# A mixture-of-experts loop: weights once into a ring, rows added onto the output by a scatter

## The chip, the cores and the metric

One NeuronCore of one Trainium2 chip runs one launch of the kernel. The metric is device time in microseconds. Engines are named as in the profile: PE (TensorE, matmuls; PEld its weight loads), DVE (VectorE), ACT (ScalarE), POOL (GpSimd), SP (SyncE, which here only issues transfers).

## The reference

One transformer-like block, all in float32, for 2048 tokens of width 1024: a modulated norm and an input projection, three mixers (short convolution, a state-space scan, windowed attention), an output projection with a residual, giving `h_mid`. The part that the change touches is the mixture of experts behind it:

```python
scores = sigmoid(t @ router_w)                     # t: 2048 x 1024, 32 experts
_, idx = top_k(scores + router_bias, 4)
wts = sel / sum(sel) * 2.5                         # sel: the scores at idx
hidden = silu(t @ w_exp_gate[e]) * (t @ w_exp_up[e]) * gates[e]     # 1024 -> 128
y = sum_e hidden @ w_exp_down[e]                   # 128 -> 1024
y = y + (silu(t @ w_sh_gate) * (t @ w_sh_up)) @ w_sh_down
out = h_mid + g2 * y
```

Each token goes to 4 of 32 experts, so there are 8192 pairs of token and expert.

## The kernel before

The block is written engine by engine with semaphores; each engine has its own list of instructions, and what stands behind a wait on an engine waits too. Everything up to the router is left as it is. The pairs are sorted by expert on the chip and cut into tiles of 128 pairs of one expert each. The number of tiles is fixed at `NT` = 95, enough for any routing; the tiles behind the last pair hold padding, and so do the unused rows of an expert's last tile.

Ahead of the loop DVE works out the tables: the rank of each expert among a token's four, the slot of each pair (`slot_f`), the token of each slot (`tok_idx`, through one-hot products on PE, `tokens`, L1983) and the expert of each tile as row numbers of its weights (`w_idx`, L1485 to L1491). PE makes the shared expert's products (`shared_in`, `shared_down`), and ACT copies them into `y` in SBUF (L926).

The loop (16 turns of 6 tiles, the last of 5, with hardware loops) does for tile n:

- POOL (`fetch`, L671) gathers the 128 token rows of tile n+1 from `x2_d` in memory (`gather_x`, L663, 512 KB, three buffers) and, once tile n-3's down product is done, the weights for tile n (`gather_w`, L668, 1.5 MB for every tile, three buffers `wx`). Both are indirect transfers on POOL's queue.
- PE turns the rows (`turn_rows`, L2022, 8 transposes), runs `down` for tile n-2 (L2031, two products of 512 columns) and `gate_and_up` for tile n-1 (L2042, 16 products of 128 columns).
- ACT and DVE each scale and shift half of the turned rows out of PSUM (L935, L1505); ACT applies silu (L943), DVE multiplies (`product`) and takes `down`'s result out of PSUM times `g2` into `yo` (`send`, L1515).
- SP stores `yo` as 128 rows of `pair_d` (L530), and once a turn loads one tile of `h_mid` from `h_d`; DVE makes `g2 * y + h_mid` of one tile of tokens a turn (`add_base`).

Behind the loop POOL waits for all stores, then for each of 16 tiles of tokens copies four columns of slot numbers (L722) and gathers the four rows of each token from `pair_d` (`gather_rows`, L731, 64 gathers of 512 KB). DVE adds each, times its gate, onto `y` (L1561), and SP stores the tile into `out` (L539).

## Time and profile before

| | |
|---|---|
| median of 3 runs | 2115.12 us (2113.86 to 2115.47) |
| profiled execution | 2112.36 us, span 2110.6 us |
| PE busy | 1852.1 us, 88% of the span |
| DVE, ACT, POOL busy | 1073.1, 534.3, 560.1 us |
| mean granted clock of PE | 0.942 |
| transfers | 402.04 MB, mean 190 GB/s |
| POOL's queue | 241.98 MB |

The span is the time from the first to the last instruction of the one execution that was profiled. A busy engine need not be at its best; a group's mean duration is that of one instruction, and since matmuls overlap, the total of a group divided by its count is less than the mean. A transfer's landing time is counted from its issue on the engine. A releaser named behind idle time is the event that came last.

### The profile page before, as it was taken

The page shows a single profiled execution, that of the slowest core. Times are in us where ns is not written, and L with a number is a line of the kernel's source. Part 1 is how long each engine was busy: PE and PEld are TensorE (multiplying, and loading weights), DVE is VectorE, ACT ScalarE, POOL GpSimd, SP SyncE. Part 2 cuts the span into 40 slices and gives each one's busy share as a digit, 9 for nine tenths or more (in the row PEclk, how much of TensorE's full clock was granted, in tenths as well). Part 3 has the DMA queues.
Part 4 walks back from the last instruction along what each step waited for, and adds up shares of the span by engine and source line. Part 5 has one row for each costly group of instructions (what it writes and reads, how often), then busy time and mean ns, then how long its engine had stood idle before and what let it go on. Part 6 is the DMA issues. An engine that isn't in the chain of part 4 may idle for free.

```text
span 2110.6 us, 29523 instructions
## 1 busy us (share of the span) xinstructions
PE 1852.1 (88%) x10889; PEld 1299.5 (62%) x10890; DVE 1073.1 (51%) x1980; ACT 534.3 (25%) x1274; POOL 560.1 (27%) x831
## 2 busy tenths in 40 slices
PE   6489999999979999989999999999999999999400
PEld 1367777677756666656455554578777778888300
DVE  8943443333257788963212125655445454554476
ACT  1101111110025566641112121422222222222100
POOL 5600000000024556530000000233333333333385
PEclk9599999999989999999999989999999999999855
DMA  8531101100052320031223130499999999999798
GB/s 306 200 82 28 28 28 28 28 8 8 6 186 100 137 66 18 25 117 65 84 76 120 60 137 3 150 371 418 417 418 408 411 419 424 426 425 423 280 367 320
DMA packets 115864, 402.04 MB, mean 190 GB/s; under 512 B 26688, under 2 KB 40000, under 8 KB 102976
## 3 DMA queue, kind: packets, MB, share of 16 engines
q0 software_dynamic: 39152, 241.98, 28.7%
q1 hardware_dynamic: 72400, 156.76, 20.2%
q10 hardware_dynamic: 4224, 2.10, 0.3%
q8 instruction: 59, 0.97, 0.2%
q14 instruction: 29, 0.24, 0.0%
HBM read 313.50 MB, written 87.29 MB: 190 GB/s over the span
## 4 chain that ended last, share of the span: by engine, by line
PE 72%; DMA 11%; DVE 9%; POOL 3%; issue 3%; ACT 2%; POOLq 0%; DVEq 0%; SPq 0%; ACTq 0%
PE banks L2042 11%; PE banks L1919 11%; PE banks L1615 11%; DMA arena<-in_w_exp,w_cur 9%; PE banks L2031 5%; PE banks L1704 5%; DVE arena L968 4%; PE banks L1792 3%; PE banks L1805 3%; PE banks L1711 3%; PE banks L1969 3%; PE banks L2022 3%; POOL arena L731 2%; PE banks L1943 2%; DVE arena L1140 1%
## 5 line engine op out<-in xcount | busy, mean ns | idle before, releaser
L2042 PEld LDWEIGHTS banks<-arena 128*128 128x128 f32 x3040 | 350.2, 192 | 76.5 <-issue 41.4
L2042 PE MATMUL banks<-arena 128*128 128x128 f32 x3040 | 358.2, 276 | 17.2 <-DMA arena<-in_w_exp,w_cur 16.0
L968 DVE TENSOR_TENSOR arena<-banks,arena 128x512 f32<-128x512 f32 (+1 forms) x243 | 153.9, 664 | 290.3 <-PE banks L1919 181.0
L968 DVE TENSOR_TENSOR arena<-arena 128x256 f32<-128x256 f32 (+13 forms) x415 | 292.2, 731 | 14.7 <-PE banks L1987 3.9
L1615 PE MATMUL banks<-arena 128*128 128x256 f32 x1056 | 236.4, 385 | 2.3 <-DVE arena L1140 2.3
L1919 PE MATMUL banks<-arena 128*128 128x512 f32 x512 | 230.9, 607 | 0.0
L1615 PEld LDWEIGHTS banks<-arena 128*128 128x128 f32 x1056 | 203.1, 193 | 31.4 <-DVE arena L1140 3.0
L935 ACT ACTIVATE arena<-banks,mod,scale 128x128 f32<-128x128 f32 x380 | 142.8, 456 | 182.8 <-PE banks L2022 182.8
L2031 PE MATMUL banks<-arena 128*128 128x512 f32 x380 | 179.1, 594 | 0.9 <-DVE arena L968 0.9
L1919 PEld LDWEIGHTS banks<-arena 128*128 128x128 f32 x512 | 97.7, 195 | 113.9 <-issue 113.9
L968 DVE TENSOR_TENSOR arena<-arena,banks 128x128 f32<-128x128 f32 (+1 forms) x111 | 29.8, 269 | 262.9 <-issue 214.1
L1505 DVE TENSOR_SCALAR arena<-banks,scale,mod 128x128 f32<-128x128 f32 x380 | 129.6, 403 | 49.3 <-PE banks L2022 49.1
L590 POOL DMA_DIRECT2D arena<-drvT_d x16 | 9.3, 583 | 522.2 <-PE banks L1659 522.2
L632 POOL TENSOR_SCALAR arena<-arena,rden 128x640 f32<-128x640 f32 (+1 forms) x128 | 98.5, 785 | 138.8 <-DVE rden L1306 138.8
L1704 PE MATMUL banks<-arena 128*128 128x512 f32 x256 | 112.5, 592 | 0.0
L1315 DVE TENSOR_REDUCE mx<-banks 128x2 f32<-128x1280 f32 (+1 forms) x64 | 93.2, 1456 | 35.9 <-PE banks L1778 35.1
L832 ACT ACTIVATE arena<-banks,negm 128x640 f32<-128x640 f32 (+1 forms) x128 | 99.5, 778 | 43.7 <-DVE negm L1318 43.7
L845 ACT ACTIVATE arena<-banks 128x512 f32<-128x512 f32 x140 | 83.7, 598 | 95.6 <-PE banks L1792 85.5
L668 POOL DMA_INDIRECT arena<-in_w_exp,w_cur x95 | 94.3, 992 | 50.4 <-issue 49.3
L1792 PE MATMUL banks<-ident,arena 128*128 128x128 f32 x624 | 98.2, 280 | 9.4 <-ACT arena L845 7.7
L1561 DVE SCALAR_TENSOR_TENSOR arena<-arena 128x1024 f32 x64 | 82.5, 1289 | 44.1 <-DMA arena<-pair_d,slot_cur 36.9
L659 POOL COPY w_cur<-arena 128x1 uint32 (+1 forms) x95 | 18.0, 190 | 313.5 <-PE banks L2031 313.2
(241 smaller groups left out, 2474.8 us busy)
## 6 DMA issues: line engine op xcount, KB each, us to landing
pair_d<-arena SPq DMA_DIRECT2D x95, 512.0 KB, 8.0
arena<-in_w_mod SPq DMA_DIRECT2D x12, 2048.0 KB, 8.1
arena<-in_x SPq DMA_DIRECT2D x16, 1024.0 KB, 5.7
h_d<-arena SPq DMA_DIRECT2D x8, 1024.0 KB, 5.3
x_d<-arena SPq DMA_DIRECT2D x8, 1024.0 KB, 4.0
arena<-h_d SPq DMA_DIRECT2D x16, 512.0 KB, 10.5
out<-arena SPq DMA_DIRECT2D x16, 512.0 KB, 6.2
arena<-in_w_in SPq DMA_DIRECT2D x2, 3072.0 KB, 15.8
```

The costliest lines, as they stand in the source:

```text
L632: ins = pool.tensor_scalar(p, p, rden[:, g % 2, j:j + 1], 1.0, ALU.mult, ALU.mult)
L668: pool.indirect_dma_start(wx[i].rearrange("p a b -> p (a b)"), None, a["w_exp"], bass.IndirectOffsetOnAxis(ap=w_cur[s % STEPS][:, :], axis ...
L832: act.activation(Pb[g % 3][:, h, 0:n], lines[:, at:at + n], ACT.Exp, bias=negm[:, g % 2, h:h + 1], scale=SCALE, accum_out=rs[:, g % 2, h:h ...
L935: ins = act.activation(xT[:, s % 2, k], PS[0][:, k * P:(k + 1) * P], ACT.Identity, scale=scale2[:, k:k + 1], bias=mod2[:, k:k + 1])
L968: return dve.tensor_tensor(o, x, z, op)
L1505: ins = dve.tensor_scalar(xT[:, s % 2, 4 + k], PS[1][:, k * P:(k + 1) * P], scale2[:, 4 + k:5 + k], mod2[:, 4 + k:5 + k], ALU.mult, ALU.add)
L1615: mm = pe.matmul(bank, w_in[:, k, col:col + P], xnT[:, b % 2, k], start=(k == 0), stop=(k == KD - 1))
L1704: mm = pe.matmul(PS[5][:, :], xnT[:, b % 2, k, t * P:(t + 1) * P], w_in[:, k, COL_Q:COL_Q + 512], start=(k == 0), stop=(k == KD - 1))
L1792: mm = pe.transpose(PS[6][:, h * P:(h + 1) * P], Pb[g % 3][:, 2 * ab + kv, at:at + P], ident[:, :])
L1919: mm = pe.matmul(PS[r], mixT[:, k, (TPB * pp + t) * P:(TPB * pp + t + 1) * P], w_out[:, k, half], start=(k == 0), stop=(k == KD - 1))
L2031: pe.matmul(PS[2 + h], hx[:, s % 2], wx[s % 3][:, 2, h * 512:(h + 1) * 512], start=True, stop=True)\
L2042: mm = pe.matmul(PS[4 + 2 * m + s % 2][:, 0:P], wx[s % 3][:, m, k * EF:(k + 1) * EF], xT[:, s % 2, k], start=(k == 0), stop=(k == KD - 1))
```

## The change

- `w_exp` is loaded one expert at a time by SP with plain transfers, each expert once, into a ring of four places of 3 x 1024 columns. SP issues the load of expert e+4 once PE has finished the last tile of expert e; it learns the number from a table (`used_w`) by loading a register from SBUF. When an expert has landed, SP counts `w_ready` up.
- PE finds a tile's place in the ring by loading a register from a table (`ring_at`), and the count to wait for from another (`need_w`): two loads in `gate_and_up`, one in `down`. The matmuls' addresses are made from the register. All engines' loops over the tiles are unrolled.
- Gate and up are one pass of 8 products: the turned tokens are the weights of the array, and 2 x 128 columns of the ring are streamed. The hidden rows then have tokens on the partitions, so PE turns them once more (`turn_h`), and ACT copies them out (`turned_h`).
- The rows of `x2_d` are 1056 wide: behind a token's 1024 values stand its 32 gates. POOL picks the gate of the tile's expert out of the gathered rows (`take_gate`, a register load and a copy), and `send` multiplies by it.
- `h_mid` is stored straight into `out`. POOL adds the shared expert's products onto `out` with four accumulating transfers of 2 MB (`add_shared`), `g2` having been multiplied into the shared down weights. Each tile's rows are then added onto `out` by an indirect accumulating transfer (`scatter`); padding rows have an index past the bound and are dropped. A scatter waits until the one before it has landed. `pair_d`, `h_d` and everything behind the loop are gone. `yo` has eight buffers.
- A padding slot gathers one of 128 cleared rows behind the tokens' rows.

The core of the diff:

```diff
@@ sync engine @@
-            def serve_turn(it):
...
+            def load_expert(e):
+                sp.dma_start(ring[:, (e % RING) * 3 * D:(e % RING + 1) * 3 * D], a["w_exp"][e * P:(e + 1) * P, :])\
+                    .then_inc(ring_in[e % RING], 16)
+
+            def announce(e):
+                sp.wait_ge(ring_in[e % RING], 16 * (e // RING + 1))
+                sp.sem_inc(w_ready, 1)
...
+            for e in range(RING):
+                load_expert(e)
+            for e in range(RING - 1):
+                announce(e)
+            sp.wait_ge(idx_done, 1)
+            for e in range(NR - RING):
+                announce(e + RING - 1)
+                last = sp.value_load(used_w[0:1, e:e + 1], min_val=2, max_val=2 * NT)
+                sp.wait_ge(yd_ps, last)
+                load_expert(e + RING)
+            announce(NR - 1)
+
+            sp.wait_ge(scattered, 16 * NT)
@@ gpsimd @@
+            pool.wait_ge(wglu_wsh_in, 32)
+            pool.tensor_tensor(wsh[:, 2], wsh[:, 2], g2bc, ALU.mult).then_inc(shared_scaled, 1)
...
+            def add_shared(b):
+
+                pool.wait_ge(ysh_out, 8 * (b + 1))
+                pool.dma_start(out[b * TW:(b + 1) * TW, :].rearrange("(t p) d -> p t d", p=P), y[:, 4 * b:4 * b + 4],
+                               accum_op=ALU.add).then_inc(shared_added, 16)
+
+            pool.wait_ge(h_stored, 16 * NPP)
+            for b in range(TB - 1):
+                add_shared(b)
...
+            def gather(n):
+                if n >= 3:
+                    pool.wait_ge(xt_ps, 2 * (n - 2))
+                    pool.wait_ge(gate_done, n - 2)
+                pool.indirect_dma_start(xg[:, n % 3], None, x2_d,
+                                        bass.IndirectOffsetOnAxis(ap=tok_cur[n % 4][:, :], axis=0)).then_inc(xg_in[n % 3], 16)
+
+            def take_gate(n):
+
+                e = pool.value_load(exp_col[0:1, n:n + 1], min_val=0, max_val=NR - 1)
+                pool.wait_ge(xg_in[n % 3], 16 * (n // 3 + 1))
+                if n >= 4:
+                    pool.wait_ge(yo_done, 2 * (n - 3))
+                pool.tensor_copy(gate[:, n % 4:n % 4 + 1], xg[:, n % 3, bass.ds(e + D, 1)]).then_inc(gate_done, 1)
+
+            def scatter(n):
+
+                pool.wait_ge(yo_done, 2 * (n + 1))
+                if n >= 1:
+                    pool.wait_ge(scattered, 16 * n)
+                link(pool.tensor_copy(row_cur[n % 2][:, :], tok_idx[:, n:n + 1]))
+                pool.indirect_dma_start(out, bass.IndirectOffsetOnAxis(ap=row_cur[n % 2][:, :], axis=0), yo[:, n % HOLD],
+                                        None, bounds_check=SEQ - 1, oob_is_err=False, compute_op=ALU.add).then_inc(scattered, 16)
...
+            for n in range(2):
+                take_tok(n)
+            gather(0)
+            add_shared(TB - 1)
+            for n in range(NT + 3):
+                if n + 2 < NT:
+                    take_tok(n + 2)
+                if n + 1 < NT:
+                    gather(n + 1)
+                if n < NT:
+                    take_gate(n)
+                if n == 3:
+                    pool.wait_ge(shared_added, 16 * TB)
+                if n >= 3:
+                    scatter(n - 3)
@@ vector @@
+            def send(n):
+                dve.wait_ge(gate_done, n + 1)
+                if n >= HOLD:
+                    dve.wait_ge(scattered, 16 * (n - HOLD + 1))
...
+                    dve.scalar_tensor_tensor(out=yo[:, n % HOLD, half], in0=PS[2 + h], scalar=gate[:, n % 4:n % 4 + 1],
+                                             in1=g2bc[:, half], op0=ALU.mult, op1=ALU.mult).then_inc(yo_done, 1)
@@ tensor @@
+            def turn_h(n):
+                pe.wait_ge(h_done, n + 1)
+                if n >= 2:
+                    pe.wait_ge(ht_out, n - 1)
+                pe.transpose(PS[6 + n % 2][:, 0:P], hx[:, n % 2], ident[:, :]).then_inc(ht_ps, 1)
+
+            def place(n):
+
+                return pe.value_load(ring_at[0:1, n:n + 1], min_val=0, max_val=(RING - 1) * 3 * D)
+
+            def gate_and_up(n):
+                need = pe.value_load(need_w[0:1, n:n + 1], min_val=1, max_val=NR)
+                at = place(n)
+                pe.wait_ge(w_ready, need)
+                pe.wait_ge(xt_act, n + 1)
+                pe.wait_ge(xt_dve, n + 1)
+                if n >= 2:
+                    pe.wait_ge(h_done, n - 1)
+                for k in range(KD):
+                    w = ring[:, bass.ds(at + k * EF, 2 * D)].rearrange("p (m c) -> p m c", c=D)[:, :, 0:EF]
+                    mm = pe.matmul(PS[4 + n % 2][:, 0:2 * EF], xT[:, n % 2, k], w, start=(k == 0), stop=(k == KD - 1))
+                mm.then_inc(gu_ps, 1)
+
+            def down(n):
+                at = place(n)
...
+                    pe.matmul(PS[2 + h], hT[:, n % 2], ring[:, bass.ds(at + 2 * D + h * 512, 512)], start=True, stop=True)\
+                        .then_inc(yd_ps, 1)
...
+            for n in range(NT + 2):
+                if n < NT:
+                    turn_rows(n)
+                if 0 <= n - 2:
+                    turn_h(n - 2)
+                if 0 <= n - 1 < NT:
+                    gate_and_up(n - 1)
+                if 0 <= n - 2:
+                    down(n - 2)
```

## Rows read from the trace of the kernel before

**Rows 1.** The page, busy tenths in 40 slices and GB/s moved

```profile
DMA  8531101100052320031223130499999999999798
GB/s 306 200 82 28 28 28 28 28 8 8 6 186 100 137 66 18 25 117 65 84 76 120 60 137 3 150 371 418 417 418 408 411 419 424 426 425 423 280 367 320
```

**Rows 2.** The stretches: busy us and instructions of each engine, clock, DMA share

```profile
1480.00:1660.00 180.00, 172.57 (x1201) 140.25 (x1199) 87.87 (x200) 49.58 (x139) 62.12 (x108) 1.00 1.01 415
...
1980.00:2111.00 131.00, 0.00 (x1) 0.00 (x0) 83.20 (x65) 0.00 (x0) 92.22 (x128) 0.52 0.88 324
```

**Rows 3.** Groups of instructions, 1340 to 2111 us: busy, mean ns | idle before, releaser

```profile
L2042 PE MATMUL banks<-arena 128*128 128x128 f32 x3040 | 358.2, 276 | 17.2 <-DMA arena<-in_w_exp,w_cur 16.0
...
L2031 PE MATMUL banks<-arena 128*128 128x512 f32 x380 | 179.1, 594 | 0.9 <-DVE arena L968 0.9
...
L2022 PE MATMUL banks<-ident,arena 128*128 128x128 f32 x760 | 98.6, 273 | 1.9 <-ACT arena L935 1.2 <-ACT arena L926 0.7
```

**Rows 4.** The chain that ended last: start us, us, what

```profile
1457.41 3.81 PE banks L2042 x32
...
1470.29 3.57 PE banks L2042 x32
...
1476.45 3.57 PE banks L2042 x32
...
1496.77 3.81 PE banks L2042 x32
```

**Rows 5.** The waits, 1364 to 1972 us: us in total, times, longest

```profile
POOL arena L668 <- issue: 49.3, 92, 0.7
...
PE banks L2042 <- DMA arena<-in_w_exp,w_cur: 16.0, 24, 1.5
```

**Rows 6.** The timeline ahead of the loop

```profile
1354.92 0.60 ACT L926 ACTIVATE arena<-banks 128x512 f32<-128x512 f32 x1 [0.26 <-PE banks L1980]
...
1357.67 0.96 POOL L663 DMA_INDIRECT arena<-x_d,tok_cur  x1 [0.15 <-POOL tok_cur L656]
...
1363.81 1.09 PE L2022 MATMUL banks<-ident,arena 128*128 128x128 f32 x8 [0.69 <-ACT arena L926]
```

**Rows 7.** The timeline behind the loop: start us, us, engine, line

```profile
1978.02 1.98 PE L2031 MATMUL banks<-arena 128*128 128x512 f32 x4 [0.44 <-DVE arena L968]
...
1983.58 1.14 POOL L722 COPY slot_cur<-arena 128x1 uint32<-128x1 uint32 x8 [21.35 <-DMA pair_d<-arena]
```

**Rows 8.** Groups of instructions, 1340 to 2111 us: the gathers of the tail

```profile
L731 POOL DMA_INDIRECT arena<-pair_d,slot_cur x64 | 69.4, 1085 | 17.6 <-issue 16.8 <-POOL slot_cur L722 0.5
```

**Rows 9.** Three lines that issue transfers: durations ns, and time to landing

```profile
L663 POOL DMA_INDIRECT arena<-x_d,tok_cur x95: 959/962/968, 1357.7 to 1950.3; - x95
DMA to landing us min/median/max: 4.3/12.3/14.1
...
L530 SPq DMA_DIRECT2D pair_d<-arena x95: 340/341/373, 1374.3 to 1980.8; - x95
DMA to landing us min/median/max: 2.6/8.0/9.9
...
L731 POOL DMA_INDIRECT arena<-pair_d,slot_cur x64: 933/965/1969, 1984.9 to 2093.2; - x64
DMA to landing us min/median/max: 4.4/6.8/9.1
```

**Rows 10.** The transfers' table: KB each, median us to landing

```profile
tab_d<-arena POOLq DMA_DIRECT2D x1, 2304.0 KB, 10.1
...
arena<-in_w_sh SPq DMA_DIRECT2D x1, 1536.0 KB, 7.1
arena<-in_w_exp,w_cur POOLq DMA_INDIRECT x95, 11.6
```

**Rows 11.** The page's groups, the drive products

```profile
L1615 PE MATMUL banks<-arena 128*128 128x256 f32 x1056 | 236.4, 385 | 2.3 <-DVE arena L1140 2.3
```

**Rows 12.** Groups of instructions, 1340 to 2111 us: POOL's copy of an index

```profile
L656 POOL COPY tok_cur<-arena 128x1 uint32 x84 | 16.1, 192 | 0.7
```

More of the change, by code:

```diff
@@ L197, in block_kernel @@
         y = cut(0, NTILE, D)
-        wx = [cut(20992 + 3 * D * i, 3, D) for i in range(3)]
-        xg = cut(30208, 3, D)
-        xT = cut(33280, 2, KD, P)
-        hb = cut(35328, D)
+        ring = cut(20992, RING * 3 * D)
+        xg = cut(33280, 3, XW)
+        xT = cut(36448, 2, KD, P)
+        yo = cut(38496, HOLD, D)
         slx = cut(16384, 2, P)
         hx = cut(16640, 2, P)
-        yo = cut(42496, 3, D)
-        gb = cut(20992, SETS * TOPK, D)
+        hT = cut(16896, 2, P)
+        gate = cut(17152, 4)
+        zero = cut(20480, 512)
         ident = sb("ident", [P, P])
@@ L1496, in _ @@
                                           op0=ALU.mult, op1=ALU.add))
-            dve.tensor_copy(tok_idx, tok_f[:, 0:NT]).then_inc(idx_done, 1)
-            def turned(it, s):
-                dve.wait_ge(xt_ps, it * (2 * STEPS) + 2 * (s + 1))
-                if not (first(it) and s < 2):
-                    dve.wait_ge(hu_ps, it * STEPS + (s - 1))
+            link(dve.tensor_scalar(pad, tok_f[:, 0:NT], 0.0, pad_row, ALU.is_equal, ALU.mult))
+            dve.scalar_tensor_tensor(out=tok_idx, in0=tok_f[:, 0:NT], scalar=-1.0, in1=pad, op0=ALU.add,
+                                     op1=ALU.add).then_inc(idx_done, 1)
@@ L1507, in turned, with product @@
                 ins.then_inc(xt_dve, 1)
-            def send(it, s):
-                if not (first(it) and s < 3):
-                    dve.wait_ge(yo_stored[s % 3], it * 32 + 16 * (s // 3))
+            def product(n):
+                dve.wait_ge(sl_out, n + 1)
+                if n >= 2:
+                    dve.wait_ge(ht_ps, n - 1)
+                tt(hx[:, n % 2], slx[:, n % 2], PS[4 + n % 2][:, EF:2 * EF], ALU.mult).then_inc(h_done, 1)
+            def send(n):
+                dve.wait_ge(gate_done, n + 1)
+                if n >= HOLD:
+                    dve.wait_ge(scattered, 16 * (n - HOLD + 1))
@@ L1524, in experts_step @@
-            def experts_step(it, s):
-                turned(it, s)
-                if not (first(it) and s < 2):
-                    send(it, s - 2)
-                if not (first(it) and s < 1):
-                    product(it, s - 1)
-            def add_base(it):
-                base = y[:, bass.ds(it, 1), :]
-                tt(base, base, g2bc.unsqueeze(1), ALU.mult).then_inc(base_mul, 1)
-                dve.wait_ge(base_mul, it + 1)
-                dve.wait_ge(hb_in, it * 16 + 16)
-                tt(base, base, hb.unsqueeze(1), ALU.add).then_inc(base_done, 1)
@@ L1555, in _ @@
[L1555 to L1564 removed]
+                    dve.wait_ge(yd_ps, 2 * n + h + 1)
@@ new lines, in send @@
+                    dve.scalar_tensor_tensor(out=yo[:, n % HOLD, half], in0=PS[2 + h], scalar=gate[:, n % 4:n % 4 + 1],
+                                             in1=g2bc[:, half], op0=ALU.mult, op1=ALU.mult).then_inc(yo_done, 1)
+            dve.wait_ge(ysh_out, 2 * NTILE)
+            dve.wait_ge(rows_ready, 64)
+            for n in range(NT + 2):
+                if n < NT:
+                    turned(n)
+                if 0 <= n - 1 < NT:
+                    product(n - 1)
+                if 0 <= n - 2:
+                    send(n - 2)
@@ L2046, in experts_step @@
-            def experts_step(it, s):
-                turn_rows(it, s)
-                if not (first(it) and s < 2):
-                    down(it, s - 2)
-                if not (first(it) and s < 1):
-                    gate_and_up(it, s - 1)
             pe.wait_ge(ysh_out, 2 * NTILE)
             pe.wait_ge(idx_done, 1)
-            for s in range(STEPS):
-                experts_step(0, s)
-            with pe.Fori(1, TURNS - 1) as it:
-                for s in range(STEPS):
-                    experts_step(it, s)
@@ L2060, in _ @@
[L2060 to L2064 removed]
+            for n in range(NT + 2):
+                if n < NT:
+                    turn_rows(n)
+                if 0 <= n - 2:
+                    turn_h(n - 2)
+                if 0 <= n - 1 < NT:
+                    gate_and_up(n - 1)
+                if 0 <= n - 2:
+                    down(n - 2)
```

316 lines of the change are left out of this document (98 added, 218 removed).

## The prediction

> **What bounds the kernel now.** I read the busy shares over time first. From about 1360 us on the transfer engines stand at nine tenths or more and move 408 to 426 GB/s, up to about 1980 us; then the rate falls to 280 to 370 GB/s [rows 1]. The table of stretches says the same in numbers: between 1480 and 1660 us TensorE is busy 172.6 of 180 us at full clock while the transfers' share is 1.01; between 1980 and 2111 us TensorE does nothing and POOL is busy 92 of 131 us [rows 2]. So there are two stretches that the change touches: the expert loop, and a tail in which the rows of the pairs are fetched back and summed.
>
> In the loop TensorE and the transfers are both near their limit, and the chain decides which one ends last. Each f32 product stands in the trace as two instructions, halves below. TensorE's work for one tile of 128 rows is 32 halves of 128 columns for gate and up (358.2/95 = 3.77 us on average), 4 halves of 512 columns for down (1.89 us) and 8 transposes (1.04 us) [rows 3], overlapping a little: a tile that waits for nothing takes 1476.45 - 1470.29 = 6.16 us, and a turn of six takes 1496.77 - 1457.41 = 39.36 us instead of 37.0 [rows 4]. Most of the rest is late weights: TensorE waited 16.0 us in 24 places for a weight gather [rows 5]. The loop is therefore bound by TensorE, with the transfers just behind; it runs from 1363.8 us [rows 6] to about 1980.0 us, 616 us. The tail is 130.6 us: its first copy on POOL starts at 1983.58 us [rows 7], and 64 gathers at 1.085 us each and the pauses between them pace it [rows 8].
>
> **The tail, removed.** No pair rows, no 64 gathers, no 64 additions, no 16 stores of the output. All 130.6 us go. What stands in its place is the last scatter: its rows leave PSUM, an index is copied, one issue (0.96 us) [rows 9] and a landing. The last 15 tiles hold padding only (worked out from the reference's inputs: the experts' counts give 80 tiles with rows, 48 of them full and 32 with 64 rows on average), so it writes nothing: about 5 us.
>
> **Weights, loaded once.** 95 x 1.5 MB become 32 x 1.5 MB, from SP. The 16 us of waits go, if the ring is early enough: an expert's load starts when the fourth expert before it is finished, and the three between hold at least 5 tiles, over 25 us, against 11.6 us for a weight gather in the full loop, issue to landing [rows 10]. I take no wait; the load's cost is its share of the transfer engines, below.
>
> **TensorE's step.** Gate and up in one pass of 256 columns halve the weight loads. The same shape in the drive products takes 236.4/1056 = 0.224 us a half [rows 11], half a 512-column half in down is 0.215 us without pauses; sixteen are 3.44 to 3.58 us, against 3.57 us in an unhindered step: I take 3.5. One transpose more is 0.13 us (an eighth of 1.04). That gives 6.2 us. New are three register loads from SBUF in TensorE's own stream per tile. Nothing of this kind is in the trace. Below, they cost nothing, since TensorE's queue holds transposes and matmuls at each place; above, I take 0.53 us each, the mean pause on POOL ahead of an instruction whose wait is worked out in registers (49.3/92) [rows 5], 1.6 us in all. The third stands behind 3.5 us of queued matmuls, the first two behind nine transposes worth 1.17 us, and I charge 0.5 us: **6.7 us**, bounds 6.2 and 7.8. What is queued behind them is everything of the tile. ScalarE gets one copy of 128 columns more, VectorE loses the additions of the base; both have slack, and the chain silu, product, transpose has down and eight transposes (2.8 us) to hide in.
>
> **The scatter, and POOL's order.** This is the new wait. POOL does not issue a scatter before the one before it has landed. Behind this wait in POOL's stream stands the gather of a later tile, and behind that TensorE: with the gather in the same stream, the eight output buffers don't help, and POOL's period becomes TensorE's. The period is the scatter's landing time, counted from its issue, plus the copy of the index (0.19 us) [rows 12] and two hand-overs of 0.1 to 0.15 us: 0.45 us. An accumulating transfer is not in the trace. Its bounds: 2.6 us, the quickest store of 512 KB, and 12.3 us, the median gather of the loop, behind a weight gather in its queue. A gather of 512 KB by POOL with quiet queues took 4.3 us (tail: 4.4) [rows 9]. A scatter that adds must read the old row too; at 419 GB/s [rows 2] 512 KB more are 1.25 us, giving 5.6. Beside it run the gather of a tile (0.54 MB) and a third of an expert's weights (0.5 MB); of their 2.5 us of transfer I let 0.8 fall on it: 6.4 us for a full tile, so a period of 6.85 us, and less than TensorE's 6.7 for a half-full or empty one. Mean of both: **6.8 us** a tile.
>
> Weighed against this: the trace has no row of an addition in flight, only the gather's 4.3 us. The Trainium skill (Collectives: The Full Stack, "The bandwidth ceiling: the fold count and why AG ≠ RS ≠ AR") says that an adding transfer isn't slow for the addition but for its two source reads, which go down the same ring, and so runs at half the rate of a copy. By it the sum is as I have it; were the addition as cheap as a copy, the landing would be 5.1 us, the tile TensorE's 6.7 us and the time 9 us less.
>
> **The start.** The products of the shared expert go out as four accumulating transfers of 2 MB, issued as ScalarE finishes each quarter; the third quarter ends at 1355.5 us [rows 6]. They are ahead of the first gathers in POOL's queue, and four experts' weights (6 MB) run beside them from about 1331 us, where the weight gathers start now too. A plain 2.25 MB transfer by POOL took 10.1 us, a load of 1.5 MB 7.1 us [rows 10]. With each accumulate counted twice, 6 + 12 MB stand ahead of gather 0 and 4 MB more ahead of gather 1: 22 MB at 419 GB/s from 1331 us on, with gaps, ends near 1387 us. Now tile 1 starts some 2.3 us behind tile 0, at about 1366 us. So **21 us** are lost; bounds 4 us (adds cost no more than copies) and 45 us. The extra table operations on VectorE and the scaling of the shared weights on POOL lie under TensorE's shared products; they cost nothing unless idx_done moves, and then about 1.5 us.
>
> **The sum.** Tile 1 at 1387, then 93 periods of 6.8 us (632), then from the last tile's transposes to the last product 15.7 us (a step of 6.7, a step without transposes of 5.4, and down of the last tile behind its silu, product and transpose, 3.6), and 6 us for the last scatter: 2041 us of span. The profiled execution took 2112.4 us around a span of 2110.6; the median of the runs is 2115.1, 4.5 above that span. I forecast 2041 + 4.5 = **2046 us**, -3.3%.
>
> **Rivals.**
> - **A: everything but TensorE is hidden.** Register loads fall under the queue, the scatter lands within 5.7 us. For it: the quiet gather's 4.3 us, and transfers that drop from about 2.6 to 2 MB a tile. Against it: the landing at 12.3 us of the same gather under load. With half of the start's loss, 1377 + 93 x 6.25 + 22 = 1980, so 1985 us. Chance 0.2.
> - **B: the scatter's landing paces the loop; slower.** Place: POOL's wait ahead of each scatter. 8.0 us (what a plain store of the same rows takes to land in the loop, median) [rows 9] give a period of 8.45 for the tiles with rows: 1387 + 78 x 8.45 + 15 x 6.7 + 22 = 2169, so 2173 us. It decides from a landing of 7.25 us: 78 x 7.7 + 100 + 1409 is the span of now. Against it: the queue is no longer full. Chance 0.18.
> - **C: all three register loads are bare; slower.** 6.2 + 1.6 = 7.8 us for all 95 tiles: 1387 + 93 x 7.8 + 22 = 2134, so 2139 us. It decides from 1.3 us a tile. Against it: the transposes queued ahead. Chance 0.06.
>   The Trainium skill (DMA: Bandwidth & Descriptors, "Latency and other measured facts") gives a register load a floor of about 600 ns and says that the compiler batches four to hide it; by that estimate a bare tile is 8.0 us and the time about 2157 us. No row shows it.
> - **D: the new parts cancel the gain**, within 0.2% (about what a measurement of this kernel can tell from no change). Chance 0.04.
>
> The forecast has 0.52. Faster is the forecast and A: 0.72; the same is D: 0.04; slower is B and C: 0.24. B and C have long upper ends (a landing of 10 us would give over 2300), so the range takes in A, C and the price given for B and no more: 1975 to 2175 us.
>
> **What would show it.** No TensorE gap of its own ahead of gate and up beyond 0.5 us: my step. Gaps of 1.5 us there, released by nothing: C. POOL waiting for its own scatter nearly each tile, and TensorE's transposes waiting for the gather of x: scatter-bound, and the landing time of the scatter tells by how much (6.4 us mine, 8 us B, under 5.7 us A). The 15 empty tiles should run at TensorE's step whatever the others do, which splits B from C. First tile: TensorE idle between 1364 and about 1385 us, waiting for a gather of x. The page should show some 100 MB less on POOL's queue. The forecast falls most easily if adding rows in memory is slower per row than two reads, since 78 periods multiply it.

## The result, and the profile after

| | before | changed |
|---|---|---|
| median | 2115.07 us | 2146.65 us (4 runs, 2134.17 to 2147.46) |
| profiled execution, span | 2110.6 us | 2144.6 us |
| PE busy | 1852.1 us | 1903.6 us |
| transfers | 402.04 MB | 247.70 MB |
| POOL's queue | 241.98 MB | 102.53 MB |

The changed kernel is slower: the ratio to the kernel before is 1.0136, 95% interval 1.0099 to 1.0174. The forecast was 2046 us, 101 us below; the direction was wrong, the time lies inside the range. Over a third of the traffic is gone and the tail of 130.6 us with it, and the time went up by 1.4%. Two single executions, one of 3921 us of the kernel before and one of 6633 us of the last kernel below, lie far outside all others and are left out here.

The page of the changed kernel, its busy shares over time and its groups (busy us, mean ns | idle time before, releaser):

```profile
DMA  8621100100053310031221320967777667767531
...
q0 software_dynamic: 32048, 102.53, 19.8%
...
DMA out<-arena,row_cur 20%; PE banks L1874 11%; PE banks L1570 11%; PE banks L1659 5%; PE banks L2002 4%; DVE arena L944 4%; DMA arena<-x_d,tok_cur 4%; PE banks L1747 3%; PE banks L1666 3%; PE banks L1760 3%; PE banks L1924 3%; PE banks L1898 2%; DVE arena L1116 1%; PE banks L2011 1%; PE banks L1937 1%
...
L2002 PE MATMUL banks<-arena 128*128 x1520 | 376.6, 404 | 34.5 <-issue 28.3
...
L1978 PE MATMUL banks<-ident,arena 128*128 128x128 f32 x760 | 109.4, 291 | 86.4 <-DMA arena<-x_d,tok_cur 86.4
...
L687 POOL DMA_INDIRECT out<-arena,row_cur x95 | 152.5, 1605 | 81.9 <-POOL row_cur L686 75.0
```

The transfer engines are no longer full in the loop (6 and 7 tenths where [rows 1] had nines), and still a transfer leads the chain that ended last: the scatter `out<-arena,row_cur`, 20% of the span. The wait for late weights is gone, and in its place PE waits for rows of x (86.4 us, 27.7 of them ahead of tiles 0 and 1). The stretches say the same (busy us and count of PE, PEld, DVE, ACT and POOL; granted clock, transfers' share, GB/s):

```profile
1370.00:1400.00 30.00, 3.09 (x14) 2.73 (x15) 1.37 (x4) 1.50 (x4) 4.48 (x9) 0.55 1.01 228
1480.00:1660.00 180.00, 155.57 (x653) 116.10 (x654) 70.86 (x159) 44.60 (x137) 70.82 (x112) 0.91 0.76 210
```

Between 1480 and 1660 us PE is busy 155.57 of 180 us where [rows 2] had 172.6, with the transfers at 0.76 instead of 1.01: neither is the limit. The waits between 1364 and 2145 us (us in total, times, longest):

```profile
POOL row_cur L686 <- DMA out<-arena,row_cur: 243.0, 73, 8.1
PE banks L1978 <- DMA arena<-x_d,tok_cur: 86.4, 29, 18.5
POOL out L687 <- POOL row_cur L686: 75.0, 89, 1.0
...
PE banks L2002 <- issue: 28.3, 48, 0.9
POOL arena L670 <- POOL tok_cur L664: 26.9, 94, 0.5
```

POOL waits for its own scatter in 73 of 95 tiles. What the loop repeats is best seen in the chain, one turn of which is (start us, us, what):

```profile
1937.20 6.25 DMA out<-arena,row_cur
1943.45 0.02 issue
1943.48 0.02 POOLq L685
1943.49 0.09 issue
1943.58 0.19 POOL row_cur L686
1943.77 0.02 issue
1943.80 0.03 POOLq L687
1943.83 0.60 issue
1944.43 0.04 POOLq L669
1944.47 0.13 issue
1944.60 6.03 DMA out<-arena,row_cur
```

A scatter takes 6.25 us from its issue to its landing. Then POOL sees the semaphore (0.13 us), copies the index (0.19 us), and another 0.83 us pass before the next scatter is issued, 0.60 us of them in one piece in which POOL waits for nothing. So a turn is 6.25 + 1.15 = 7.40 us, and nothing of it overlaps. Over the whole kernel, the scatter's, the gather's and the four shared additions' landings (min, median, max), in this order:

```profile
DMA to landing us min/median/max: 2.7/6.1/11.3
```

```profile
DMA to landing us min/median/max: 3.9/5.9/26.8
```

```profile
DMA to landing us min/median/max: 20.8/23.6/27.3
```

The start and the padding tiles, from the timeline of PE:

```profile
1387.73 1.94 PE L1978 MATMUL banks<-ident,arena 128*128 128x128 f32 x8 [18.48 <-DMA arena<-x_d,tok_cur]
1398.85 1.97 PE L1978 MATMUL banks<-ident,arena 128*128 128x128 f32 x8 [9.18 <-DMA arena<-x_d,tok_cur]
...
2064.35 1.04 PE L1978 MATMUL banks<-ident,arena 128*128 128x128 f32 x8
...
2070.50 1.04 PE L1978 MATMUL banks<-ident,arena 128*128 128x128 f32 x8
```

Tile 1 is turned at 1398.85 us. In the tiles of padding, whose scatters drop every row (landing 2.7 us at the least), a clean step of PE is 6.15 us, as fast as one before [rows 4]. The register loads don't show in it, and the ninth transpose (0.11 us) is made good by gate and up, which take 3.45 us instead of 3.57. With its pauses the mean step from tile 81 to tile 94 is 6.47 us. From tile 1 to tile 81 it is 636.8 us, 7.96 us a tile.

### The profile page after: what moved, and what is told of

Read it like the earlier page. It is cut to its first block, busy times and chain, and to the rows that moved or that the text cites. A ratio compares the mean times of both kernels' runs of the same rounds, so it can differ in the third digit from the quotient of the medians.

```text
span 2144.6 us, 27700 instructions
## 1 busy us (share of the span) xinstructions
PE 1903.6 (89%) x9465; PEld 1288.2 (60%) x9465; DVE 979.2 (46%) x1885; ACT 550.9 (26%) x1369; POOL 555.5 (26%) x802
## 2 busy tenths in 40 slices
DMA packets 97621, 247.70 MB, mean 115 GB/s; under 512 B 30417, under 2 KB 43729, under 8 KB 92753
## 3 DMA queue, kind: packets, MB, share of 16 engines
q0 software_dynamic: 32048, 102.53, 19.8%
## 4 chain that ended last, share of the span: by engine, by line
PE 58%; DMA 25%; DVE 9%; issue 4%; ACT 2%; POOL 1%; POOLq 0%; DVEq 0%; SPq 0%; ACTq 0%
DMA out<-arena,row_cur 20%; PE banks L1874 11%; PE banks L1570 11%; PE banks L1659 5%; PE banks L2002 4%; DVE arena L944 4%; DMA arena<-x_d,tok_cur 4%; PE banks L1747 3%; PE banks L1666 3%; PE banks L1760 3%; PE banks L1924 3%; PE banks L1898 2%; DVE arena L1116 1%; PE banks L2011 1%; PE banks L1937 1%
## 5 line engine op out<-in xcount | busy, mean ns | idle before, releaser
L2002 PE MATMUL banks<-arena 128*128 x1520 | 376.6, 404 | 34.5 <-issue 28.3
L2002 PEld LDWEIGHTS banks<-arena 128*128 128x128 f32 x1520 | 300.3, 203 | 91.8 <-issue 49.0
L944 DVE TENSOR_TENSOR arena<-arena 128x256 f32<-128x256 f32 (+13 forms) x383 | 252.2, 688 | 17.5 <-PE banks L1944 8.5
L1874 PE MATMUL banks<-arena 128*128 128x512 f32 x512 | 232.5, 610 | 0.0
L1570 PEld LDWEIGHTS banks<-arena 128*128 128x128 f32 x1056 | 202.6, 193 | 31.3 <-DVE arena L1116 3.1
L1978 PE MATMUL banks<-ident,arena 128*128 128x128 f32 x760 | 109.4, 291 | 86.4 <-DMA arena<-x_d,tok_cur 86.4
L1978 PEld LDWEIGHTS banks<-ident,arena 128*128 128x128 f32 x760 | 93.6, 150 | 145.1 <-DMA arena<-x_d,tok_cur 96.4
L2011 PE MATMUL banks<-arena 128*128 x380 | 178.7, 592 | 0.5 <-ACT arena L913 0.5
L687 POOL DMA_INDIRECT out<-arena,row_cur x95 | 152.5, 1605 | 81.9 <-POOL row_cur L686 75.0
L1874 PEld LDWEIGHTS banks<-arena 128*128 128x128 f32 x512 | 98.3, 196 | 114.9 <-issue 114.9
L944 DVE TENSOR_TENSOR arena<-banks,arena 128x512 f32<-128x512 f32 (+1 forms) x53 | 32.4, 611 | 291.0 <-PE banks L1874 181.8
L1508 DVE SCALAR_TENSOR_TENSOR arena<-banks,arena 128x512 f32<-128x512 f32 x190 | 142.7, 751 | 35.8 <-PE banks L2011 33.2
L1659 PE MATMUL banks<-arena 128*128 128x512 f32 x256 | 112.5, 592 | 0.0
## 6 DMA issues: line engine op xcount, KB each, us to landing
out<-arena POOLq DMA_DIRECT2D x4, 2048.0 KB, 23.6
```

The lines of the kernel that those rows point to most:

```text
L687: pool.indirect_dma_start(out, bass.IndirectOffsetOnAxis(ap=row_cur[n % 2][:, :], axis=0), yo[:, n % HOLD], None, bounds_check=SEQ - 1, oo ...
L944: return dve.tensor_tensor(o, x, z, op)
L1508: dve.scalar_tensor_tensor(out=yo[:, n % HOLD, half], in0=PS[2 + h], scalar=gate[:, n % 4:n % 4 + 1], in1=g2bc[:, half], op0=ALU.mult, op1 ...
L1570: mm = pe.matmul(bank, w_in[:, k, col:col + P], xnT[:, b % 2, k], start=(k == 0), stop=(k == KD - 1))
L1659: mm = pe.matmul(PS[5][:, :], xnT[:, b % 2, k, t * P:(t + 1) * P], w_in[:, k, COL_Q:COL_Q + 512], start=(k == 0), stop=(k == KD - 1))
L1874: mm = pe.matmul(PS[r], mixT[:, k, (TPB * pp + t) * P:(TPB * pp + t + 1) * P], w_out[:, k, half], start=(k == 0), stop=(k == KD - 1))
```

## Experiments

Times of different groups of runs are compared through their ratio to the kernel before, which ran beside each group (median 2112.5 us beside the first four experiments, 2105.5 us beside the stored rows, the doubled register loads and the three costs undone, 2112.8 us beside the others). Runs without an interval were timed once, and so was the kernel before where its time was 2105.5 us. Where a kernel was timed four or ten times, its times spread over up to 20 us, so smaller differences are not read from single runs.

### Adding or only writing

```diff
-  None, bounds_check=SEQ - 1, oob_is_err=False, compute_op=ALU.add)
+  None, bounds_check=SEQ - 1, oob_is_err=False)
```

> The scatter of each tile writes its rows instead of adding them; the output therefore holds only the last writer of each token. Theory S (the loop runs at the scatter's landing plus 1.0 us on POOL, and adding costs the second read of 512 KB, 1.25 us): the landing's median falls from 6.1 to about 4.9 us, the period of a tile from 7.96 to about 6.5, and the time to about 2030 us. Rival (the addition is free, the landing is all latency and queueing): landing 6.1 us and 2146 us as before.

Measured: 2023.34 us, ratio 0.958. Landing of the scatter (min, median, max):

```profile
DMA to landing us min/median/max: 2.1/3.3/8.6
```

The addition costs 6.1 - 3.3 = 2.8 us of landing a tile, not the 1.25 us that I had derived from reading 512 KB once more. The issue itself is a part of the landing time and keeps POOL busy for 1.61 us with the addition and 1.01 us without, so up to 0.6 of the 2.8 us may be POOL's. It decides the sign: without it the change would have gained 4%.

### Two chains of scatters

```diff
-  if n >= 1:
-      pool.wait_ge(scattered, 16 * n)
+  if n >= 2:
+      pool.wait_ge(scattered[n % 2], 16 * (n // 2))
...
-  pool.indirect_dma_start(out, ...
+  pool.indirect_dma_start((out, out2_d)[n % 2], ...
```

> Even tiles are added onto the output, odd tiles onto a second array in memory that is never summed into it (the output lacks the odd tiles' rows); a scatter then waits only for the one two before it. Theory S: the serial wait goes, POOL's own work of some 4.3 us a tile is under TensorE's 6.16, and the period falls to about 6.4 with a few late gathers left: about 2020 us. Rival (the transfers' throughput paces the loop, not the wait): each landing grows to 10 us or more and the period stays above 7.5: over 2110 us.

Measured: 2040.48 us, ratio 0.966, although each scatter lands a little later (2.8/6.5/11.4 us). The mean period of the first 80 scatters falls from 7.99 to 6.72 us, and what POOL waits for ahead of one is now the tile's result:

```profile
POOL row_cur L689 <- DVE arena L1512: 197.7, 89, 9.9
```

The serial wait, not the transfers' capacity, holds the loop: lifting it alone is worth 101 us against the changed kernel (1.0136 - 0.9659, of 2115).

### Gathers two tiles ahead

```diff
   gather(0)
+  gather(1)
   add_shared(TB - 1)
...
-  if n + 1 < NT:
-      gather(n + 1)
+  if n + 2 < NT:
+      gather(n + 2)
```

> The gather of x runs two tiles ahead with four buffers; everything else as in the changed kernel. Theory G (the periods of 9 to 12 us come when a gather lands late behind an expert's load, TensorE runs dry, and POOL stands at the gate behind it): those periods fall to about 7.2 us, 80 x 0.75 = 60 us less, 2085 us. Theory S alone (every tile is slow because of the scatter): no change beyond 10 us, 2140 us.

Measured: 2146.42 us, ratio 1.0134 (1.0087 to 1.0182), the changed kernel's own. PE's waits for rows of x stay (85.6 us in 28 places), and POOL's for its scatter grow from 243.0 to 309.0 us. The equal time hides two changes. Gather 1 is now issued ahead of the last shared addition, and tile 1 starts at 1387.65 us instead of 1398.85; the loop takes as much longer, 8.11 us a tile from tile 1 to tile 81 instead of 7.96. A gather issued a tile earlier doesn't shorten the period. That PE waits for it only because it stands behind a scatter in POOL's stream fits this, but no run shows it by itself.

### No expert loads in the loop

```diff
   sp.wait_ge(yd_ps, last)
-  load_expert(e + RING)
+  sp.sem_inc(ring_in[e % RING], 16)
```

> Experts 4 to 31 are not loaded; their tiles use what lies in the ring (wrong products for them), all waits and counts stay. Theory G: gathers land in 4 to 6 us throughout, no period above 8 us, about 7.1 us a tile with rows, 2080 us. If this and the gather two tiles ahead give the same time, the loads cost only through the late gathers; if this one is over 20 us faster, they also lengthen every scatter.

Measured: 2084.66 us, ratio 0.9868, 57 us less than the changed kernel. The scatter's median stays and its long cases go:

```profile
DMA to landing us min/median/max: 2.7/6.2/7.7
```

The mean period of the first 80 scatters falls from 7.99 to 7.30 us. So SP's loads don't slow every scatter; each of them stretches a few scatters and gathers to 9 to 12 us, and the serial chain passes the delay on. They show where an expert ends, since its last tile, the one that may be partly filled, releases a load: in the changed kernel the median period is 7.37 us for the 48 full tiles and 8.76 us for the eight with 100 to 123 rows, and without the loads it is 7.43 us for both. One of these in the changed kernel's chain:

```profile
1906.96 10.67 DMA arena<-x_d,tok_cur
...
1917.67 1.09 PE banks L1978 x8
...
1919.53 6.76 PE banks L2002 x16
```

A gather takes 10.67 us, and the gate and up block behind it takes 6.76 us instead of 3.72. The stretch of that block shows why (the granted clock is the number behind POOL's):

```profile
1919.00:1926.00 7.00, 6.47 (x16) 5.20 (x17) 1.17 (x4) 1.04 (x4) 3.07 (x5) 0.52 0.61 121
```

PE had stood idle for 4.01 us ahead of 1899.32 us and for 2.04 us ahead of 1917.67 us, and now runs at the lower of its two levels (1.2 of 2.4 GHz). Of the 95 blocks of a run, 14 take over 4.5 us in the changed kernel, 2 in the one without loads and 3 in the one with two chains: a late gather is paid a second time through the clock.

### The index copied ahead of the waits

```diff
+  link(pool.tensor_copy(row_cur[n % 2][:, :], tok_idx[:, n:n + 1]))
   pool.wait_ge(yo_done, 2 * (n + 1))
   if n >= 1:
       pool.wait_ge(scattered, 16 * n)
-  link(pool.tensor_copy(row_cur[n % 2][:, :], tok_idx[:, n:n + 1]))
```

> POOL copies the scatter's index ahead of the wait for the scatter before it, not behind it. Theory S: landing to next issue is 1.0 us of serial work (0.1 to the copy, 0.18 copy, 0.84 to the issue); with the copy ahead of the wait all but some 0.4 us goes, 0.6 x 78 tiles = 47 us less, 2100 us. Rival (the 0.84 us is the indirect issue's own start-up, wherever the copy stands): 0.2 x 78 = 16 us less, 2130 us.

Measured: 2120.49 us, ratio 1.0035 (1.0011 to 1.0059), 21 us less than the changed kernel. That is 0.27 us a tile for 80 tiles, about the copy and its semaphore, by which the chain's hand-over gets shorter (0.92 us instead of 1.15). The 0.60 us ahead of the issue stay, as the chain of the experiment with three costs undone shows; I had expected them to go with the copy.

### No accumulating transfers for the shared products

```diff
   for b in range(TB - 1):
-      add_shared(b)
+      pool.wait_ge(ysh_out, 8 * (b + 1))
...
-  add_shared(TB - 1)
+  pool.wait_ge(ysh_out, 8 * TB)
...
-  if n == 3:
-      pool.wait_ge(shared_added, 16 * TB)
```

> The four accumulating transfers of the shared expert's products are left out (the output lacks the shared expert); all else stays. Theory: they alone hold up the first gathers; tile 0 starts within 3 us of the last shared product and tile 1 within 5 us of it, some 25 us earlier than in the changed kernel: 2121 us. Rival (the four experts' loads of 6 MB hold them up): tile 1 comes no more than 10 us earlier.

Measured: 2108.99 us, ratio 0.998, 33 us less than the changed kernel. Tile 1:

```profile
1369.90 1.97 PE L1976 MATMUL banks<-ident,arena 128*128 128x128 f32 x8 [3.59 <-DMA arena<-x_d,tok_cur]
```

It is turned at 1369.90 us instead of 1398.85; POOL copies the first indices at 1359.08 instead of 1363.80 us, so 5 of the 29 us lie ahead of these transfers and 24 are theirs. They are nearly the whole of the start's loss.

### The cheap repairs together

The index copied early, gathers two ahead, and the last two shared additions issued behind the first three gathers:

```diff
-  for b in range(TB - 1):
+  for b in range(TB - 2):
       add_shared(b)
...
+  if n == 0:
+      add_shared(TB - 2)
+      add_shared(TB - 1)
```

> A whole kernel: index copied early, gathers two tiles ahead, and gathers 0 to 2 issued ahead of the last two shared additions. Theory S: the early index's gain as in that run (about 45 us), and some 15 us of the start: about 2085 us, faster than the kernel before. Rival (the start's loss only moves to tile 3, which then waits for the additions): no more than the early index alone.

Measured: 2110.5 us, ratio 0.999 (0.9966 to 1.0015): no gain over the kernel before. Tile 1 starts at 1371.59 us, but tile 3 then waits for its rows until 1392.34 us; a part of the loss only moved.

### Rows stored, not scattered

```diff
-  pool.indirect_dma_start(out, bass.IndirectOffsetOnAxis(ap=row_cur[n % 2][:, :], axis=0), yo[:, n % HOLD],
-                          None, bounds_check=SEQ - 1, oob_is_err=False, compute_op=ALU.add).then_inc(scattered, 16)
+  pool.dma_start(pair_d[n * P:(n + 1) * P, :], yo[:, n % HOLD]).then_inc(scattered[n % HOLD], 16)
```

> The scatter is replaced by a plain store of the same 512 KB to consecutive rows of a scratch tensor, issued by POOL at the same place; four output buffers with a semaphore each, so that no store waits for the one before it. The rows are not added onto the output: it lacks the routed part. The sum over the tiles by the theory that the one-at-a-time additions pace the loop: with them gone the loop is TensorE's, 6.16 us a tile; tile 1 at 1398.85 as in the changed kernel, 93 periods of 6.16, 22 us behind: span 1994, time 1996 to 2005 us. A rival, that the transfer engines are still the limit with 0.5 MB stored, 0.54 MB gathered and 0.5 MB of weights a tile: then periods stay at 6.6 us or more and the time is 2037 us or more.

Measured: 1997.4 us, ratio 0.949, inside the range expected (2007 us on the scale of the first median). PE of this kernel between 1480 and 1660 us:

```profile
1480.00:1660.00 180.00, 177.59 (x831) 135.79 (x830) 89.90 (x201) 56.20 (x173) 56.19 (x115) 1.00 0.81 274
```

PE is busy 177.59 of 180 us with the transfers' share at 0.81. This is rival A's loop, with the start's loss in it. The changed kernel is 137 us slower (1.0136 - 0.9487, of 2115). Of these, 101 us are the serial wait, which two chains lift while every addition stays. The other 36 us are what this run leaves out beside the wait, the addition, the indirect addressing and the copy of the index; no run parts these three at two chains.

### Three more register loads on PE

On top of the two chains, each load doubled: two more ahead of gate and up, one more ahead of down.

```diff
+  place(n)
+  place(n)
   need = pe.value_load(need_w[0:1, n:n + 1], min_val=1, max_val=NR)
   at = place(n)
...
+  place(n)
   at = place(n)
   pe.wait_ge(ht_out, n + 1)
```

> The kernel with two chains of scatters (2040.48 us, TensorE-bound) with three more register loads from SBUF in TensorE's stream for each tile, at the places of the present ones (two ahead of gate and up, one ahead of down), so six instead of three. Theory: they are worked off by TensorE's sequencer while products queued ahead of them still run: no change, 2038 to 2046 us. Rival (the prediction's rival C): each is bare at 0.53 us, 3 x 0.53 x 95 = 151 us, 2190 us. Between: only the second of a group shows, 0.5 us a tile, 2088 us.

Measured: 2114.65 us, ratio 1.0044; I had expected no change and it is 81 us over the kernel with two chains (1.0044 - 0.9659). With three loads, a clean tile of the kernel with two chains:

```profile
1720.58 1.04 PE L1982 MATMUL banks<-ident,arena 128*128 128x128 f32 x8
1721.45 0.27 PE L1990 MATMUL banks<-ident,arena 128*128 128x128 f32 x1
1721.59 3.72 PE L2006 MATMUL banks<-arena 128*128 x16
...
1726.86 1.04 PE L1982 MATMUL banks<-ident,arena 128*128 128x128 f32 x8
```

and with six:

```profile
1710.71 1.04 PE L1982 MATMUL banks<-ident,arena 128*128 128x128 f32 x8
1711.59 0.27 PE L1990 MATMUL banks<-ident,arena 128*128 128x128 f32 x1
1712.76 3.71 PE L2008 MATMUL banks<-arena 128*128 x16 [0.90 <-issue]
...
1718.03 1.04 PE L1982 MATMUL banks<-ident,arena 128*128 128x128 f32 x8
```

From the hidden rows' transpose to gate and up it is 0.14 us with two loads and 1.17 us with four, so two more cost 1.03 us; the step goes from 6.28 to 7.32 us, so the one ahead of down hides under 3.7 us of products.

PE's queue has records of the loads themselves. With two chains and three loads a tile (ns, min/median/max), the first of a tile and the other two:

```profile
L1997 PEldq TENSOR_LOAD <-arena x95: 297/347/1181, 1394.5 to 2020.4; - x95
L1994 PEldq TENSOR_LOAD <-arena x190: 295/301/751, 1395.4 to 2026.4; - x190
```

A quick load takes 0.30 us, and from the start of one load to the start of the next it is 0.65 us (1709.84, 1710.49, 1711.14 and 1711.77 us ahead of the block at 1712.76), with the arithmetic on the register in between. The first starts 0.87 us ahead of the tile's transposes at 1710.71, as the queue runs ahead of the products. Two more loads take 1.29 us and cost 1.03, so two loads leave an estimated 0.26 us to spare. The Trainium skill (DMA: Bandwidth & Descriptors, "Latency and other measured facts") gives a register load a floor of about 600 ns; this trace has loads of 0.30 us by their own record, below it, and 0.65 us from one load to the next.

The two loads aren't always hidden: in the kernel with two chains PE pauses ahead of gate and up in 41 places, 19.0 us in all, with three loads a tile; in the one that stores its rows in 10 places, 3.0 us. The loads' records show what separates most of these tiles. In the 35 tiles of the kernel with two chains in which both loads take at most 0.45 us and start at least 0.6 us ahead of the transposes, PE never pauses; in the 18 in which the first takes over 0.9 us it always does, 0.48 us on average. Why some loads take up to 1.18 us is open.

### The three separate costs undone together

```diff
-  load_expert(e + RING)
+  sp.sem_inc(ring_in[e % RING], 16)
...
   for b in range(TB - 1):
-      add_shared(b)
+      pool.wait_ge(ysh_out, 8 * (b + 1))
...
+  link(pool.tensor_copy(row_cur[n % 2][:, :], tok_idx[:, n:n + 1]))
   pool.wait_ge(yo_done, 2 * (n + 1))
```

> The three separate edits together: index copied ahead of the waits, experts 4 to 31 not loaded, the four accumulating transfers of the shared products left out; the sum of additions stays in one chain. If the three costs are separate they add up: 2146.65 - 26 - 62 - 37 = 2021 us. If the loads and the index hand-over overlap less or more, the period tells: a landing of 6.2 us and 0.3 us from landing to the next issue give 6.5 us a tile, so tile 1 at 1370, 78 x 6.5 + 15 x 6.16 + 22: span 1991, 1994 us. Rival: TensorE's step of 6.16 us already binds, 1370 + 93 x 6.16 + 22 = 1965, 1968 us.

Measured: 2032.01 us, ratio 0.965. Singly the three gave 57, 21 and 33 us, 111 in all; together 103 us (1.0136 - 0.9651, of 2115): separate costs, within what single runs can tell. The bare chain of this kernel, with the gathers of x as the main other traffic of the loop (the transfers' share is 0.64):

```profile
1601.61 6.39 DMA out<-arena,row_cur
...
1608.15 0.60 issue
...
1608.92 6.21 DMA out<-arena,row_cur
```

Even here this turn is 6.39 + 0.92 = 7.31 us, and the median for a full tile is 7.11, over PE's 6.16: with each addition waiting for the one before it, this chain doesn't keep up with the loop, even with those three costs gone. My expected 1994 us had 6.5 us a tile, with 0.3 us for the hand-over; it is 0.92, with the 0.60 us ahead of the issue in it.

The periods of this kernel's first 80 scatters, sorted by the rows that a tile really holds (from the reference's counts of each expert):

| rows of the tile | tiles | period, median (min to max) |
|---|---|---|
| 128 | 48 | 7.11 us (6.84 to 7.87) |
| 100 to 123 | 8 | 7.12 us (6.87 to 8.47) |
| 62 to 92 | 8 | 6.97 us (6.74 to 7.48) |
| 39 to 58 | 8 | 6.93 us (6.61 to 7.78) |
| 6 to 28 | 8 | 5.45 us (5.21 to 6.52) |

A tile of 45 rows takes 7.01 us, a full one 7.11. Dropped padding rows buy almost nothing until the tile is nearly empty, so the landing isn't bytes at a rate, as I had priced it.

### Two sums, and one addition of them at the end

The experiments point to a whole kernel: even tiles are added onto `out` and odd ones onto a second array that SP fills with the shared products by plain stores, each with a chain of its own; the index is copied early, gathers go two ahead, and four transfers add the second array onto the first at the end.

```diff
+  sp.dma_start(out2_d[b * TW:(b + 1) * TW, :].rearrange("(t p) d -> p t d", p=P), y[:, 4 * b:4 * b + 4])
...
+  pool.wait_ge(scattered[0], 16 * ((NT + 1) // 2))
+  pool.wait_ge(scattered[1], 16 * (NT // 2))
+  for b in range(TB):
+      pool.dma_start(out[b * TW:(b + 1) * TW, :].rearrange("(t p) d -> p t d", p=P),
+                     out2_d[b * TW:(b + 1) * TW, :].rearrange("(t p) d -> p t d", p=P),
+                     accum_op=ALU.add).then_inc(merged, 16)
```

> A whole kernel: even tiles are added onto the output (which holds the residual), odd tiles onto a second array, which SP has filled with the shared expert's products by plain stores; two chains of scatters; at the end four accumulating transfers of 2 MB add the second array onto the output. Theory S: loop as with two chains (2040 us), start about 15 to 20 us earlier since the products are stored and not added, and the final addition 45 us: about 2065 us. Rival (memory to memory additions are much slower than 10 us for 2 MB, as in the start, where they landed in 23.6 us): 2110 us and more.

Measured: 2040.8 us (median of three executions), ratio 0.9642 (0.9607 to 0.9678), the fastest whole kernel here. Most of the start's loss is gone (tile 1 at 1372.62 us), the loop runs at 6.45 us a tile, and the new end is visible in POOL's timeline:

```profile
1989.72 1.56 POOL L687 DMA_INDIRECT out<-arena,row_cur  x1 [0.81 <-POOL row_cur L683]
1992.73 5.21 POOL L711 DMA_DIRECT2D out<-out_d  x4 [1.45 <-DMA out<-arena,row_cur]
```

From 1992.73 us to the span's end at 2041.9 us the four additions of 2 MB (27.1 us each, median landing) run with nothing beside them: 49 us that replace the 130.6 us of the old tail.

## Why the prediction was wrong

The forecast's sum against the trace of the changed kernel:

| | forecast | measured |
|---|---|---|
| tile 1 turned at | 1387 | 1398.85 |
| 93 periods to the last tile's transposes | 632 (6.8 each) | 720.9 (80 of 7.96, 13 of 6.47) |
| from there to the end | 21.7 | 24.8 |
| span | 2041 | 2144.6 |

**The tail, removed: right.** Gathers, additions and stores behind the loop are gone, and the end is 24.8 us behind the last transposes, 3 us over the forecast.

**Weights, loaded once: right for PE, about right for the rest.** PE waits for no weights. The loads cost 57 us through the scatters and gathers that they stretch, 0.69 us a tile. I had put 0.8 us of contention into the landing, for the loads and the gathers together. What I had wrong is where it falls: I took partly filled tiles for the cheap ones, and the load that each expert's last tile releases makes most of them the slow ones (median periods of 8.76, 8.14 and 7.69 us at 100 to 123, 62 to 92 and 39 to 58 rows, 7.37 us for a full tile).

**TensorE's step: the mechanism right, the size off.** The forecast was 6.7 us, and it is 6.15 in a clean tile; the 0.5 us for registers are not there. A load holds the queue for 0.65 us, more than the 0.53 us assumed, but it starts up to 0.87 us ahead of the transposes, and two quick ones are hidden with an estimated 0.26 us to spare. Slow or late loads leave 28.3 us of pauses in 48 places over the whole loop. Rival C, all three bare, is refuted. This term had little weight in the loop, since PE doesn't pace it.

**The scatter's period: the step that failed.** I had 5.6 us of bare landing + 0.8 of contention + 0.45 of hand-over = 6.85 us, and 6.8 us as the mean. Measured are 6.2 us bare (6.08 to 6.39 in the chain with no loads), 0.7 of contention and 1.15 of hand-over, 8.05 together, and 7.96 as the mean over tiles. The contention is that of the loads; what the gathers add is within the 6.2. Two of the three terms were too low:
- *The addition.* I priced it as 512 KB read once more at 419 GB/s, 1.25 us; by experiment it is 2.8 us (3.3 to 6.1), and it hardly shrinks with the rows. By luck the other part of the same term was too high: I had 4.3 us, a quiet gather, for the transfer without addition, and it is 3.3. So the landing was only 0.6 us too low, where the addition alone was 1.55. The page that I weighed it against in the Trainium skill ("Collectives: The Full Stack", "The bandwidth ceiling: the fold count and why AG ≠ RS ≠ AR") finds half the rate where a transfer adds, for a ReduceScatter over a ring of cores against an AllGather. Here the ratio of the two landings comes near that, 6.1 / 3.3 = 1.85, but no run shows that a second read is the reason, and a landing that hardly changes between 39 and 128 rows speaks against bytes alone.
- *The hand-over.* I added up a copy of 0.19 us and two pauses. What I left out is the time that POOL takes from the copy to the issue of this transfer, 0.60 + 0.23 us. In a chain in which each link waits for the last it is paid 80 times. [rows 5] have a like pause of the same queue, 49.3/92 = 0.53 us ahead of each weight gather, and I used it for the registers on PE only. But not every indirect issue has it: ahead of the gather of x in the changed kernel it is 26.9/94 = 0.29 us. The scatter differs from that gather by a register written with its bound, right ahead of the 0.60 us (`POOLq L687` in the chain), and by the addition; without the addition the pause is the same. No run left out the bound, so what the 0.60 us are stays open.

By the means this step cost (7.96 - 6.8) x 80 = 93 us, of the 103.6 us by which the span missed. The 13 padding periods gave back 4 us against 6.8 each, the start took 12 us more than forecast and the end 3.

**The start: 21 us forecast.** Tile 1 moved from 1366.15 to 1398.85 us, 33 us. About 6 us of it lie ahead of the shared additions, since PE's last block of shared products starts at 1362.19 us in this execution and at 1356.06 in that of before, so the change itself cost some 27. Without the four transfers tile 1 is 29 us earlier. The mechanism was right and the price a quarter too low.

**The rivals.** B is what happened: POOL's wait for its own scatter paces the loop. Its condition was put on the wrong number. It asked for a landing of 7.25 us, and the landing was 6.1; but the period of 7.7 us behind that figure was passed with 7.96, as the hand-over was 0.7 us more than the 0.45 that linked them. Its chance of 0.18 rested on the landing of a store under full queues (8.0 us, a period of 8.45); it needed less than that, only that addition and hand-over, neither of them seen in the trace of before, both came out above my values. That the time lies inside the range is owed to B, and not to the sum behind the forecast. A's loop nearly exists once the rows are stored without a chain (6.27 us a tile).

## What to carry to other kernels

Where a transfer must land before the next one is issued, its whole latency is a period: write out landing, semaphore, every instruction up to the issue and the issue's own dispatch, and compare that with the busiest engine's step before counting bytes saved. The bytes saved (154 MB here) are worth little once transfers aren't the limit, and a serial chain passes on each late landing, where before gathers of 12.3 us hardly held PE. Two independent chains with the sums added once at the end, together with the early index, the gathers further ahead and stored shared products, turned +1.4% into -3.6%.

## What the runs showed of the hardware that I had not expected

- An accumulating indirect scatter of 128 rows of 4 KB lands in 6.1 us, the same scatter without addition in 3.3 us, one with every row dropped in 2.7 us at the least. Between 39 and 128 kept rows the period of a chain of them hardly changes (6.9 to 7.1 us). Why is not settled: no run varied the row's size or the order of the rows.
- POOL is busy 1.57 to 1.64 us with an accumulating indirect issue, and 0.97 to 1.02 us with the plain one. Idle time between the index's copy and the issue is the same for both, 75.0/89 = 0.84 and 79.2/93 = 0.85 us; ahead of the gather of x, which has no bound, it is 26.9/94 = 0.29 us.
- An accumulating transfer of 2 MB took 23.6 us from SBUF with other traffic beside it; four from memory to memory took 49 us with none, 8 MB added.
- Behind pauses of PE of 4.01 and 2.04 us a block of products ran at a granted clock of 0.52 and took 6.76 us instead of 3.72.
- A register load from SBUF in PE's queue takes 0.30 us by its record when quick and up to 1.18 us with two chains (1.42 us in the changed kernel), and 0.65 us pass from one quick load to the next.
